# Gate projections ahead of stick-breaking, low parts kept in place, and routing by the eight largest

**Profile.** One profiled execution on the slowest core, in us unless ns is written; L12 is line 12 of the kernel. 1 busy time (PEld: TensorE's weight loads), 2 busy tenths in 40 slices (PEclk: granted clock), 3 DMA queues, 4 the chain that ended last, 5 costly groups with the idle time before them and its releaser, 6 DMA issues.

```text
span 999.8 us, 14160 instructions
## 1 busy us (share of the span) xinstructions
PE 914.5 (91%) x5649; PEld 605.8 (61%) x5661; DVE 414.0 (41%) x889; ACT 275.9 (28%) x455; POOL 297.9 (30%) x251
## 2 busy tenths in 40 slices
PE   3899999999999999999989999999998989888985
PEld 1589999987999988997633434434433334333431
DVE  3401167436642257578853333323332232222327
ACT  1563544344576488351420000000000000000110
POOL 7255655450434353750101111111111111111204
PEclk9999999999999999999999999999999999999998
DMA  9977055456767754496798999999999999999992
GB/s 351 269 189 151 4 123 130 85 132 216 231 175 245 168 195 138 138 343 252 274 422 331 428 423 426 426 423 425 427 424 427 425 427 425 426 426 425 426 362 94
DMA packets 58491, 295.63 MB, mean 296 GB/s; under 512 B 7593, under 2 KB 9265, under 8 KB 44554
## 3 DMA queue, kind: packets, MB, share of 16 engines
q1 hardware_dynamic: 47512, 277.41, 75.1%
q10 hardware_dynamic: 4914, 9.28, 2.6%
q0 software_dynamic: 6016, 8.26, 2.4%
HBM read 291.55 MB, written 14.70 MB: 306 GB/s over the span
## 4 chain that ended last, share of the span: by engine, by line
PE 55%; DMA 30%; DVE 8%; ACT 3%; issue 3%; SPq 0%; ACTq 0%; POOLq 0%
DMA ring<-in_w_exp_up 19%; PE bank L1575 15%; PE bank L1181 7%; PE bank L1598 7%; PE bank L1183 6%; PE bank L1182 6%; DMA ring<-in_w_in 5%; DMA ring<-in_w_cond 2%; DMA expert_inputs<-hf 1%; DMA ring<-in_w_branch_a 1%; PE bank L1565 1%; DVE hf L2147 1%; PE bank L1587 1%; ACT hf L1026 1%; PE bank L1114 1%
## 5 line engine op out<-in xcount | busy, mean ns | idle before, releaser
L1575 PE MATMUL bank<-ring,hf 128*64 128x512 f32 x992 | 222.2, 600 | 14.8 <-DMA ring<-in_w_exp_up 14.7
L624 POOL TENSOR_TENSOR w_lo<-ring,w_hi 128x1024 fp32r<-128x1024 f32 x72 | 177.3, 2472 | 183.8 <-ACT w_hi L834 183.7
L1181 PE MATMUL bank<-h_hi,w_hi 128*128 128x320 f32 x568 | 179.9, 317 | 3.4 <-ACT vb L783 1.9
L1183 PE MATMUL bank<-h_hi,w_lo 128*128 128x320 f32 x568 | 175.5, 309 | 0.0
L1575 PEld LDWEIGHTS bank<-ring,hf 128*64 128x64 f32 x992 | 78.7, 138 | 155.4 <-issue 155.4
L1026 ACT ACTIVATE hf<-bank 64x512 f32<-64x512 f32 x31 | 18.2, 588 | 429.2 <-PE bank L1575 429.2
L1598 PE MATMUL bank<-ring,he 128*64 128x512 f32 x512 | 130.8, 658 | 0.6 <-DVE he L2151 0.5
L1182 PE MATMUL bank<-h_lo,w_hi 128*128 128x320 f32 x376 | 116.1, 309 | 0.0
L1181 PEld LDWEIGHTS bank<-h_hi,w_hi 128*128 128x128 f32 x568 | 106.7, 188 | 8.7 <-ACT vb L783 2.3
L1183 PEld LDWEIGHTS bank<-h_hi,w_lo 128*128 128x128 f32 x568 | 106.6, 188 | 0.0
L2147 DVE TENSOR_TENSOR hf<-hf,bank 64x512 f32<-64x512 f32 x31 | 21.4, 690 | 200.3 <-ACT hf L1026 200.3
(11 more groups left out here) (423 smaller groups left out, 1274.8 us busy)
## 6 DMA issues: line engine op xcount, KB each, us to landing
ring<-in_w_exp_down SPq DMA_DIRECT2D x32, 2048.0 KB, 30.4
ring<-in_w_exp_gate SPq DMA_DIRECT2D x31, 2048.0 KB, 28.1
ring<-in_w_exp_up SPq DMA_DIRECT2D x31, 2048.0 KB, 32.1
ring<-in_w_in SPq DMA_DIRECT2D x14, 2048.0 KB, 13.8
cond_slot<-in_w_cond SPq DMA_DIRECT2D x8, 2048.0 KB, 8.1
ring<-in_w_cond SPq DMA_DIRECT2D x3, 2048.0 KB, 17.3
extra<-in_w_in SPq DMA_DIRECT2D x2, 2048.0 KB, 22.3
ring<-in_w_branch_b SPq DMA_DIRECT2D x2, 2048.0 KB, 10.9
```

The lines of the kernel that those rows point to most:

```text
L624: pool.tensor_tensor(w_lo_of[slot][:, :, c], raw[:, :, c], w_hi[:, :, c].bitcast(F32), ALU.subtract)\
L1181: mm(b, hi[:, k, c], x_hi[:, k, :], start=(k == 0), stop=False)
L1183: last = mm(b, lo[:, k, c], x_hi[:, k, :], start=False, stop=(k == KT - 1))
L1575: last = mm(bank[1][64 * q:64 * q + 64, :], xg[:, k % 4, k // 4, :], ring[s + q][:, k * FF:k * FF + FF], start=(k == 0), stop=(k == KT - 1 ...
```

**Old kernel.**

| what | before |
|---|---|
| time, median of three | 1001.35 us |
| profiled execution, its time and its span | 1001.57 us, 999.8 us |
| TensorE busy | 914.5 us (91%) |
| VectorE, ScalarE, GpSimd busy | 414.0, 275.9, 297.9 us |
| DMA rate by slices of 25 us, 425 to 600 us | 343, 252, 274, 422, 331, 428, 423 GB/s |
| DMA rate by slices of 3.75 us, 525 to 540 us | 353, 109, 390, 243 GB/s |
| mean granted clock of TensorE | 0.977 |

**Computes.**

```python
h    = layer_norm(x) * (1 + scale_m) + shift_m          # scale, shift, gates: silu(c) @ w_cond + b_cond
proj = h @ w_in     # qa ka va ga lra | qb kb vb | gate_a gate_b   (ga, gta, gtb are the gates in the kernel)
oa, state = gla_chunked(qa, ka, va, log_a, state0)       # gated linear attention
oa   = rms_norm_heads(oa) * silu(ga)
ob   = stick_breaking(qb, [cache_k, kb], [cache_v, vb])
mix  = (sigmoid(gate_a) * (oa @ w_branch_a) + sigmoid(gate_b) * (ob @ w_branch_b)) @ w_out
x    = layer_norm(ALPHA * x + gate_m * mix, ln1)
h    = layer_norm(x) * (1 + scale_f) + shift_f
# routing: the best of 4 groups, in it the 2 best of 8 experts, 32 experts in all
x    = layer_norm(ALPHA * x + gate_f * sum over chosen e of
                  w_e * (silu(h @ gate_e) * (h @ up_e)) @ down_e, ln2)
# outputs: x, and the new kb, vb and states
```

**Modification.** Five things are moved or replaced. The rows' low parts are no longer copied: `obT` gets another place, so that the gate projections can go on reading them. Two gate projections (ga 0 and 1) stand ahead of stick-breaking, one behind the turned cache keys, one in place of ten idle products, and the conditioning chunks are spread anew. The key stores, the routing loads and one piece of the output weights' low part come earlier. In routing the two searches for a maximum become `max` (the eight largest) and `max_index`. Expert 0's down product stands ahead of the turn of expert 1's gathered rows, and VectorE makes expert 2's one-hot rows earlier.

```diff
 LEVELS = 8
+LATER_CONDS = (4, 6, 9, 11, 14, 16, 19, 22)
+GATES_BY = (4, 7, 10, 13, 16, 19, 22, 24)
...
-            if n % 3 == 1:
-                cond(4 + n // 3, COND_SLOT)
+            if n in LATER_CONDS:
+                cond(4 + LATER_CONDS.index(n), COND_SLOT)
...
         s1_.close()
-        obT = sb("obT", [P, KT, T], F32, s1)
+        sb("unused_values", [P, KT, T], F32, s1)
...
+        s2_ = ExitStack()
+        obT = sb("obT", [P, KT, T], F32, s2_)
+        s2_.close()
         oa_hi = sb("oa_hi", [P, KT, T], F32R, s2)
-        h_lo2 = oa_hi
...
                     return group_index("bb", KT - 1) + 1
                 if DENSE[i][2] == COND_SLOT and len(before) == 1:
-                    return group_index("ga", 0)
+                    return group_index("ga", 1)
...
             pool.dma_start(x1[0:64, 2, :], a["x_sample"][0]).then_inc(S["x1_in"], 16)
-            rest(PROJECTIONS.index(group_index("ba", 0)) + 3)
+            rest(PROJECTIONS.index(group_index("bb", 0)) + 4)
             pool.dma_start(w_route[:, :, 0:NG], a["w_group"][0].rearrange("(k p) n -> p k n", p=P)).then_inc(S["x1_in"], 16)
             pool.dma_start(w_route[:, :, NG:NG + E], a["w_router"][0].rearrange("(k p) n -> p k n", p=P)).then_inc(S["x1_in"], 16)
-            rest(PROJECTIONS.index(group_index("ba", 0)) + 4)
+            rest(PROJECTIONS.index(group_index("bb", 0)) + 5)
             pool.dma_start(b_route[:, 0:NG], a["b_group"][0].partition_broadcast(P)).then_inc(S["x1_in"], 16)
             pool.dma_start(b_route[:, NG:NG + E], a["b_router"][0].partition_broadcast(P)).then_inc(S["x1_in"], 16)
...
-                if i == 19:
+                if i in (19, 20):
 
                     act.wait_ge(S["lev_ps"], LEVELS + 1)
-                    for h in range(GH):
+                    for h in ((0, 1), (2, 3))[i - 19]:
                         for part in (prompt, sample):
                             b = part(bt)[:, h, :]
                             n = SEQ if part is prompt else DSEQ
-                            X.activation(part(ke)[:, h, :], b, ACT.Exp, scale=-1.0, bias=b[:, n - 1:n])
-                    last = X.activation(sample(pd[1]), sample(bt), ACT.Exp)
-                    last.then_inc(S["kd_ready"], 1)
+                            last = X.activation(part(ke)[:, h, :], b, ACT.Exp, scale=-1.0, bias=b[:, n - 1:n])
+                    if i == 20:
+                        X.activation(sample(pd[1]), sample(bt), ACT.Exp).then_inc(S["kd_ready"], 1)
...
             act.dma_start(out["sb_v_sample"][0, 0].rearrange("s h d -> s (h d)"), vb[0:64, 2, :]).then_inc(S["gla_stored"], 16)
+            act.wait_ge(S["lev_taken"], LEVELS + 1)
+            take("ga", 0)
...
 
+            take("ga", 1)
...
-            done = 0
+            done = 2
...
+                while done < GATES_BY[min(j, KT - 1)]:
                     take(*gates[done])
...
+                if j == 2:
+                    act.wait_ge(S["kb_tok"], 6)
+                    act.dma_start(out["sb_k_prompt"][0, 0].rearrange("(t p) h d -> p t (h d)", p=P), kbtok[:, 0:2, :]).then_inc(S["stored"], 16)
+                    act.dma_start(out["sb_k_sample"][0, 0].rearrange("s h d -> s (h d)"), kbtok[0:64, 2, :]).then_inc(S["stored"], 16)
                 act.wait_ge(S["oa_ready"], j + 1)
                 X.activation(oa_hi[:, j, :], ga[:, j, :], ACT.Copy).then_inc(S["oa_hi_ready"], 1)
 
-            act.wait_ge(S["kb_tok"], 6)
-            act.dma_start(out["sb_k_prompt"][0, 0].rearrange("(t p) h d -> p t (h d)", p=P), kbtok[:, 0:2, :]).then_inc(S["stored"], 16)
-            act.dma_start(out["sb_k_sample"][0, 0].rearrange("s h d -> s (h d)"), kbtok[0:64, 2, :]).then_inc(S["stored"], 16)
...
 
+            feat(h_hi, h_lo1)
             pe.wait_ge(S["ket_ready"], 3)
             pe.wait_ge(S["ck_ready"], 2)
...
-            idle_products(bank[3], 10)
-            pe.wait_ge(S["h_moved"], 1)
+            feat(h_hi, h_lo1)
...
-                while done < min(24, (j + 1) * 3):
-                    feat(h_hi, h_lo2)
+                while done < GATES_BY[min(j, KT - 1)]:
+                    feat(h_hi, h_lo1)
                     extras()
...
 
-            idle_products(bank[3], 16)
+            idle_products(bank[3], 11)
...
             index(2)
             turn_hidden(0, gs_first)
+            down(0, 0, use_0)
             turn_rows(1, 1, 16)
-            down(0, 0, use_0)
             pe.wait_ge(S["half_in"], 32)
...
                 ins.then_inc(S["go_ready"], 1)
             V.tensor_copy(tri_r[:, :], neg_tri[:, :])
             V.tensor_copy(ones_r[:, :], neg_ones[:, :])
-            V.tensor_copy(h_lo2[:, :, :], h_lo1[:, :, :]).then_inc(S["h_moved"], 1)
             dve.wait_ge(S["go_ready"], 6)
...
                     m_rest(j - 1)
-                for q in {4: (0,), 5: (1,), 6: (2, 3)}.get(j, ()):
+                for q in {4: (0, 1), 5: (2,), 6: (3,)}.get(j, ()):
                     out_rest(q)
...
             ch.done()
-            first_max(selm, e_iota[:, :, :], E, r1[:, 1, :], tmp32, oh1)
-            op(V.scalar_tensor_tensor(out=selm, in0=oh1, scalar=2 * NEG, in1=selm, op0=ALU.mult, op1=ALU.add))
-            first_max(selm, e_iota[:, :, :], E, r1[:, 2, :], tmp32, oh2[:, :, :])
-            V.tensor_tensor(r1[:, 4, :], r1[:, 2, :], r1[:, 1, :], ALU.subtract).then_inc(S["ex_in"], 1)
+            for t in range(3):
+                ch.add(V.max(top8[:, t, :], r32[0][:, t, :]))
+            ch.done()
+            for t in range(3):
+                ch.add(V.max_index(top8_at[:, t, :], top8[:, t, :], r32[0][:, t, :]))
+            V.tensor_tensor(r1[:, 4, :], top8[:, :, 1], top8[:, :, 0], ALU.subtract).then_inc(S["ex_in"], 1)
+            ch.done()
+            op(V.tensor_copy(top2_at[:, :, :], top8_at[:, :, 0:2]))
+            for n, oh in enumerate((oh1, oh2[:, :, :])):
+                ch.add(V.tensor_tensor(oh, e_iota[:, :, :], wide(top2_at[:, :, n], E), ALU.is_equal))
+            ch.done()
             op(V.tensor_tensor(chosen[:, :, :], oh1, oh2[:, :, :], ALU.add))
...
             one_hots(1, 1, None, SLOT_TURNS[1])
             indexed(1, 1)
+            one_hots(2, 2, None, SLOT_TURNS[2])
 
...
             V.tensor_copy(plan_i[0:1, 2 * OVER:2 * OVER + 1], bank[4][0:1, 128:129]).then_inc(S["plan_ready"], 1)
-            one_hots(2, 2, None, SLOT_TURNS[2])
             gated(0, gs_first)
...
```

More of the change, by code:

```diff
@@ L308, in build @@
         oh2 = sb("oh2", [P, 3, E])
+        top8 = sb("top8", [P, 3, EPG])
+        top8_at = sb("top8_at", [P, 3, EPG], mybir.dt.uint32)
+        top2_at = sb("top2_at", [P, 3, 2])
         chosen = sb("chosen", [P, 3, E], BF16)
@@ L353, in build @@
         names = """const_ready rows_in x_in lra_in misc_in vecs_in x1_in cols_t silu_ready mod_ready xn_ready xn_t xt_ready
-            h_dve h_act h_pool hi_ready lo_ready lra_hi lra_lo h_moved ob_hi_ready ob_lo_ready cond_in
+            h_dve h_act h_pool hi_ready lo_ready lra_hi lra_lo ob_hi_ready ob_lo_ready cond_in
             proj_ready taken_act taken_dve xla_ps la_ready b_ps b_ready dec_ready exp_ready pd_ready lev_ps
@@ L935, in _ @@
                     soft_log()
-                while done < min(len(gates), (j + 1) * 3):
+                while done < GATES_BY[min(j, KT - 1)]:
                     take(*gates[done])
```

**Estimate beforehand.** TensorE was taken to bound the kernel up to about 480 us, expert weights' loads alternating with their products from about 727 us. Waits 5.8, output weights 0.5 and down product 2.5 sum to 8.8 us, giving 992.5 us, range 988.0 to 997.5.

**Effect.** Run time went up by 0.74%.

The change made the kernel slower: 1009.86 us (median of nine runs, 1007.92 to 1015.57) beside 1002.41 us for the kernel before on the same chips (1000.62 to 1005.08), a ratio of 1.0074 with a 95% interval of 1.0057 to 1.0092. The profiled execution took 1009.86 us, its span is 1008.1 us.

The account below looks back on a forecast made before the run.

Parts of the forecast that it names:

- 7.2 us of projections: Two gate projections of 3.6 us each, taken out of stick-breaking, where TensorE was said to have no idle time.
- 5.8 us of old waits: Ahead of stick-breaking TensorE waited 2.8 and 3.0 us; the moved projections were to fill both waits, winning 5.8 us.
- The other way: Stick-breaking waits for ScalarE and VectorE, early key stores slow branch A's weights: 6 us returned, 2 more lost, 1003.5 us; slower: 0.05.
- The output weights' low part, 0.5 us: An earlier piece of output weights may give up to 1 us more; the sum counts 0.5 us.
- Routing, 1 us: In routing ten operations of 0.26 us become fewer, about 1 us, hidden behind the gather and not in the sum.
- the down product first, 2.5 us: Expert 0's down product first frees its buffer 4 to 6 us sooner; 2.5 of 5.4 us lost by the stream won.

**Why the prediction was wrong.**

**Main cause.** The change shifted the gate projections against stick-breaking's eight pairs of heads. After each projection that it takes, ScalarE makes the high part of the weights three projections on. Twice this step now stood last ahead of the next pair's exponentials and needed a weight chunk that had not arrived: ScalarE sat in the wait for 8.0 and 5.6 us, the exponentials were computed only behind it, and TensorE ran out of work. With nothing altered but that ScalarE makes those two high parts after the exponentials, the kernel took 1001.4 us instead of 1009.9 us, 0.9988 of the time before instead of 1.0074. With both projections and the conditioning chunks back in their old places and all else as changed it took 1000.9 us, so the loss hangs on that shift and not on the other parts of the change.

**The second cause.** The first pair lost one of its three projections and the conditioning products (2.0 us) that had stood among them. From its scores to the last low part of its sums 14.0 us pass on ScalarE and VectorE, 1.0 us more than before; what was left gave TensorE 10.0 us of work, it waited 4.1 us, and after that its granted clock was 0.50, the level of 1.2 GHz, for 4.2 us. With the high parts put off as above, three projections in the first pair again and the later pairs shifted to match, this wait was gone and the kernel took 998.0 us, 0.9940 of the time before. With the high parts where the change had them, one projection ahead and three in the first pair, the wait was gone too, but the kernel took 1011.2 us: the waits behind ScalarE remained.

**The step that failed.** The prediction said that 7.2 us of projections could be taken out of stick-breaking because TensorE had no idle time there, and that the 5.8 us of old waits ahead of it were then won. The old waits did go: TensorE is busy for all of the 20.5 us from 219.5 to 240 us. The way from the cache keys to the first scores took 23.1 us instead of 20.9 us with two projections (7.1 us) more in it, so 4.9 us were won. That is less than 5.8 us, because TensorE turned the cache keys until 220.0 us and of the first wait, put at 2.8 us, stood idle for only 1.5 us:

```profile
221.47 3.69 PE L1305 MATMUL bank<-va,la 128*128 128x256 f32 x16 [1.47 <-DVE ckT L1850]
```

What failed is the other end of the move, which the sum put at nothing. TensorE was busy in stick-breaking because the projections were the cover for a chain over ScalarE, VectorE and back; the chain did not get shorter when work was taken from beside it. From the first scores to the first key block the kernel took 152.4 us instead of 143.7 us with 7.1 us of work less, a loss of 15.8 us against the 4.9 us won. TensorE's new waits there are 4.1, 3.2, 1.7 and 2.9 us, 11.9 us together; the lower clock behind them adds to it, by my estimate up to 2.1 us for the 4.2 us at 0.50, and up to 1.7 and 1.6 us for 4.0 us at 0.58 and 5.0 us at 0.69.

**The other way, named but too small.** The prediction's strongest way to the other side was that stick-breaking waits for ScalarE and VectorE with two projections fewer beside it and that the early key stores slow branch A's weights, 1003.5 us at a chance of 0.05. The first half is the kind of thing that happened, but it saw only the lack of cover, worth 3.4 us, and not the order on ScalarE, worth 8.5 us. The sign was in the trace of the kernel before, where ScalarE stood 7.0 us in such a wait ahead of pair 6 (counted from 0):

```profile
348.10 1.06 ACT L834 ACTIVATE w_hi<-ring 128x1024 fp32r<-128x1024 f32 x1 [6.99 <-DMA ring<-in_w_in]
```

TensorE got away there with a wait of 1.1 us for ScalarE. The kernel gives the projections and the conditioning products three result buffers, and in that pair two projections and the conditioning products could run before one of them had to come free. In pair 3 after the change a turn of earlier conditioning rows had taken one of the three, and the conditioning products waited 3.2 us for ScalarE to take the first projection. That the turn's place made this wait longer than the one of before is read from the order of the groups and was not run by itself.

**The output weights' low part, 0.5 us.** The term was right in kind, for TensorE's wait for that low part fell from 2.3 to 0.9 us, and a wait of 1.6 us for GpSimd's low parts went too. The branches and the output projection took 108.0 us after the change instead of 111.1 us. But with the two projections back between the pairs and all else changed they took 111.2 us: the same waits were shorter there, but TensorE waited 1.5 us for VectorE's `ga`, and the stretch's granted clock was 0.98 instead of 1.00. Of the five kernels that have these moves, the three that reach this stretch by 385.3 us have that wait of 1.5 us, the two that reach it at 392.7 and 396.0 us do not; so part of the 3.1 us seems to hang on the changed kernel's lateness. No run tests that.

**Routing, 1 us, and the down product first, 2.5 us.** The routing step was right in kind: 3.3 us became 1.7 us. The down product was to free its buffer 4 to 6 us sooner. It started 4.2 us earlier against the norm's third turn, but took 6.54 instead of 4.91 us at a lower clock (0.55 instead of 0.73), so it ended 2.6 us earlier, and expert 1 began 0.9 us earlier. From the third norm turn to the end 1.1 us were won instead of 2.5 us. This term is smaller than its spread: with the granted clock at 1.00 right behind that turn the rest of the kernel took 504.1 us (changed kernel) and 504.3 us (high parts put off) beside 505.2 us before, but in the profiled executions of the three other variants of the changed kernel (projections back, one projection ahead, high parts put off with three in the first pair) the clock was 0.50 to 0.69 over the 10 us behind the turn, in the same code, and the rest took 506.4 to 508.7 us.

**What remains.** With both causes mended the stretch from the cache keys to the first key block took 161.8 us, 2.8 us less than before, not the 5.8 us forecast. The 4.9 us ahead of stick-breaking were won there as well, and 2.1 us lost again behind; three waits for conditioning weights, 3.0 us together against 1.0 us before, are part of that loss.

**What to carry to other kernels.**

Work that fills a chain's latency is not free to be moved because its engine is busy: ask first how long the chain beside it is (here 13 to 14 us in the first pair) and how much cover stays. When work shifts against a loop, look on every engine for the wait on a prefetch that now stands right ahead of the loop's critical step, and put it behind that step. A gain that appears downstream of a delay is to be checked with the delay taken away. And before a wait is counted as won, look whether the engine worked in part of it.

**What the runs showed of the hardware.**

VectorE's small steps of the sums took 0.43 us (the cast) and 0.69 us (the subtraction) when they began while GpSimd stood still, and 1.87 and 2.71 us while GpSimd's 2.4 us subtractions of weights ran. GpSimd starts on those when ScalarE has made a high part, which it does right behind the logarithms, so the slow form came just when the low part was waited for. It is no effect of the change: in the kernel before the same two steps took 1.90 and 2.78 us. The Trainium skill, "SBUF — State Buffer", section "Who interferes with whom", says that VectorE's copies and casts in a fast mode, and its operations with two inputs in SBUF, take turns with GpSimd on a shared port pair, the later one waiting for the whole instruction; the trace agrees, with those numbers.

TensorE's granted clock fell to 0.50 right behind a hole of 4.4 us in which it was busy for 0.30 us, and was 1.00 again 4.2 us later. In the first 5 us behind the third norm turn it was 1.00 in two of the profiled executions, 0.50 in two and 0.62 in one, all of kernels whose code there is the same. The busy share ahead of it does not tell them apart: 9 us ahead of the turn stands a stretch of 4.0 us in which TensorE was busy for 3.3 us in each of the first four, and over the 2 us behind it the granted clock was 1.00 in the first two and 0.72 and 0.74, on its way to 0.50, in the other two. The cause stays open.
